# Decode-state precompute of a hybrid decoder layer: from the vector engine to GpSimd

**Profiler page.** The page is one execution under the profiler, slowest core; times in us unless marked ns, Lnnn a source line. Parts: engine busy times, 40 slices in busy tenths (PEclk is TensorE's granted clock), DMA queues, the critical chain, the costliest instruction groups (busy, mean ns, idle before and its releaser), DMA issues.

```text
span 1067.5 us, 15169 instructions; the slowest of 8 cores (1055.2 to 1067.5 us)
## 1 busy us (share of the span) xinstructions
PE 871.8 (82%) x5016; PEld 846.3 (79%) x5016; DVE 613.0 (57%) x839; ACT 436.5 (41%) x548; POOL 230.7 (22%) x579
## 2 busy tenths in 40 slices
PE   2678876997997887697889998877788979989784
PEld 1678876997997877687889898777778869989674
DVE  0453468488394477224947647457633775858545
ACT  3121256075383333123817656252211753717523
POOL 5121011121130033100424212004210332323100
PEclk9899898998998898888999999989888989999987
DMA  9987635786646289763888777329966487887522
GB/s 260 264 164 181 154 80 157 174 207 168 163 121 192 83 169 263 220 140 79 207 188 194 201 159 197 118 80 263 185 170 146 88 227 160 208 187 197 162 74 106
DMA packets 149437, 180.31 MB, mean 169 GB/s; under 512 B 3568, under 2 KB 108784, under 8 KB 149360
## 3 DMA queue, kind: packets, MB, share of 16 engines
q0 software_dynamic: 141024, 159.67, 63.7%
q1 hardware_dynamic: 8336, 19.66, 6.3%
HBM read 169.87 MB, written 9.81 MB: 168 GB/s over the span
## 4 chain that ended last, share of the span: by engine, by line
PE 52%; DVE 24%; issue 9%; ACT 8%; DMA 5%; POOL 2%; DVEq 1%; ACTq 0%; POOLq 0%
PE PS L271 28%; PE PS L285 21%; DVE SCR L296 12%; ACT SCR L290 6%; DMA WS<-w_in 5%; DVE SCR L293 4%; DVE R L293 3%; DVE GB L293 2%; PE PS L407 2%; POOL WS L248 1%; DVEq L781 1%; POOL INVC L319 1%; ACT GB L290 1%; DVE H L296 1%; DVE DROW L296 1%
## 5 line engine op out<-in xcount | busy, mean ns | idle before, releaser
L271 PE MATMUL PS<-H,WS 128*128 128x344 f32 x2688 | 447.6, 328 | 26.9 <-ACT SCR L290 13.2
L271 PEld LDWEIGHTS PS<-H,WS 128*128 128x128 f32 x2688 | 439.5, 194 | 32.8 <-issue 32.6
L296 DVE SCALAR_TENSOR_TENSOR SCR<-SCR,VEC 128x688 f32<-128x688 f32 (+1 forms) x288 | 265.0, 929 | 92.1 <-ACT SCR L290 75.1
L290 ACT ACTIVATE SCR<-PS 128x688 f32<-128x688 f32 x180 | 130.5, 734 | 228.3 <-PE PS L271 147.1
L293 DVE TENSOR_TENSOR R<-PS,R 128x688 f32<-128x688 f32 x96 | 80.6, 871 | 165.3 <-PE PS L285 84.0
L290 ACT ACTIVATE SCR<-SCR,VEC 128x688 f32<-128x688 f32 x144 | 139.1, 966 | 72.7 <-DVE SCR L293 53.5
L285 PE MATMUL PS<-GB,WS 128*128 128x344 f32 x720 | 129.0, 344 | 45.8 <-ACT SCR L290 36.8
L285 PEld LDWEIGHTS PS<-GB,WS 128*128 128x128 f32 x720 | 126.0, 208 | 48.8 <-issue 48.8
L271 PE MATMUL PS<-GB,WS 128*128 128x344 f32 x720 | 124.2, 328 | 17.1 <-DVE R L293 17.1
L271 PEld LDWEIGHTS PS<-GB,WS 128*128 128x128 f32 x720 | 117.7, 193 | 20.2 <-issue 20.2
L285 PE MATMUL PS<-H,WS 128*128 128x344 f32 x576 | 110.8, 361 | 26.9 <-DVE H L296 24.7
(11 more groups left out here) (59 smaller groups left out, 392.0 us busy)
## 6 DMA issues: line engine op xcount, KB each, us to landing
WS<-w_up POOLq DMA_DIRECT2D x66, 1024.0 KB, 8.6
WS<-w_down POOLq DMA_DIRECT2D x12, 2048.0 KB, 9.9
WS<-w_in POOLq DMA_DIRECT2D x36, 512.0 KB, 14.9
WS<-w_out POOLq DMA_DIRECT2D x6, 2048.0 KB, 10.5
WS<-w_gate POOLq DMA_DIRECT2D x6, 2048.0 KB, 9.9
WS<-w_down POOLq DMA_DIRECT2D x6, 1536.0 KB, 7.9
WS<-w_in POOLq DMA_DIRECT2D x3, 2048.0 KB, 9.8
R<-xT SPq DMA_DIRECT2D x2, 2752.0 KB, 26.4
```

Source lines behind the costliest of these rows:

```text
L271: ins = e.matmul(o, l, r_, start=st, stop=sp)
L290: P.op("act", (lambda e: e.activation(out=out, in_=in_, func=func, **kw)), r=r, w=w)
L296: P.op("dve", (lambda e: e.scalar_tensor_tensor(out=out, in0=in0, scalar=scalar, in1=in1, op0=op0, op1=op1)), r=r, w=w)
```

**Timings so far.**

| what | value |
|---|---|
| time, median of 2 runs | 1092.35 us (1070.24 and 1114.46) |
| profiled execution, own time | 1069.04 us |
| profiled execution, span | 1067.5 us |
| granted clock, mean over cores | 0.922 to 0.929 |
| PE busy | 871.8 us (82%) |
| DVE busy | 613.0 us (57%), 839 instructions |
| ACT busy | 436.5 us (41%) |
| POOL busy | 230.7 us (22%), 579 instructions |
| chain that ended last | PE 52%, DVE 24%, issue 9%, ACT 8%, DMA 5%, POOL 2% |

**Computes.**

```python
def causal_dwconv(z, prev, w, b):
    T = z.shape[1]
    ext = jnp.concatenate([prev.astype(z.dtype), z], axis=1)
    y = sum(ext[:, k:k + T] * w[k] for k in range(CONV_K)) + b
    return y, ext[:, -(CONV_K - 1):]
...
    # pool_mix: means over the last 2, 4, 8 or 16 rows, minus the row itself
    cs = jnp.cumsum(ext.astype(jnp.float32), axis=1)
...
    r = r + jnp.concatenate([y_pool, y_conv], axis=-1) @ w_out
    h2 = rmsnorm(r, g_ffn)
    up, ffn_new = causal_dwconv(h2 @ w_up, ffn_prev, ffn_conv_w, ffn_conv_b)
    a, v = jnp.split(up, 2, axis=-1)
    r = r + (jax.nn.silu(a) * v) @ w_down
```

**Modification.** All 52 pieces are issued to GpSimd. The fused multiply-add of the convolution pieces becomes a multiply in place on the second state row (`SCs[:, 1]`, `SFs[:, 1]`) and an add. As `SCs[:, 1]` no longer holds the input afterwards, the output row `ncs[:, 0]` is copied from the input in memory, early, as `nfs[:, 0]` was before.

```diff
         P.dma("sp", "semO", lambda e: e.dma_start(out=nfs_d[:, 0, :, :], in_=sf_d[:, 1, :, :]))
+        P.dma("sp", "semO", lambda e: e.dma_start(out=ncs_d[:, 0, :, :], in_=sc_d[:, 1, :, :]))
...
+            def ptt(out, in0, in1, op, r, w):
+                P.op("pool", (lambda e: e.tensor_tensor(out=out, in0=in0, in1=in1, op=op)), r=r, w=w)
+
+            def pts(out, in0, col, r, w):
+                P.op("pool", (lambda e: e.tensor_scalar(out=out, in0=in0, scalar1=vcol(col), scalar2=1.0,
+                                                        op0=ALU.mult, op1=ALU.mult)), r=r, w=w)
+
             def p_pools():
-                P.op("dve", lambda e: e.tensor_copy(out=PACC[:, :, :], in_=SPs[:, 14, :, :]), r=["SPs"],
-                     w=["PACC"])
-                P.op("dve", lambda e: e.tensor_copy(out=POOLS[:, 0, :], in_=PACC[:, 0, :]), r=["PACC"],
-                     w=[("POOLS", 0)])
+                pcopy(PACC[:, :, :], SPs[:, 14, :, :], r=["SPs"], w=["PACC"])
+                pcopy(POOLS[:, 0, :], PACC[:, 0, :], r=["PACC"], w=[("POOLS", 0)])
...
                 def p_g(g=g, rows=rows):
                     for rw in rows:
-                        P.op("dve", (lambda e, rw=rw: e.tensor_tensor(out=PACC[:, :, :], in0=PACC[:, :, :],
-                                                                      in1=SPs[:, rw, :, :], op=ALU.add)),
-                             r=["PACC", "SPs"], w=["PACC"])
-                    P.op("dve", (lambda e, g=g: e.tensor_copy(out=POOLS[:, g, :], in_=PACC[:, g, :])),
-                         r=["PACC"], w=[("POOLS", g)])
+                        ptt(PACC[:, :, :], PACC[:, :, :], SPs[:, rw, :, :], ALU.add, r=["PACC", "SPs"],
+                            w=["PACC"])
+                    pcopy(POOLS[:, g, :], PACC[:, g, :], r=["PACC"], w=[("POOLS", g)])
...
             def p_s(c):
-                P.op("dve", (lambda e: e.tensor_scalar(out=BASES[:, c, :], in0=SFs[:, 0, c, :],
-                                                       scalar1=vcol(FW + c), scalar2=None, op0=ALU.mult)),
-                     r=["SFs", "VEC"], w=[("UPS_base", c)])
-                stt(BASES[:, c, :], SFs[:, 1, c, :], vcol(FW + 44 + c), BASES[:, c, :], ALU.mult, ALU.add,
-                    r=["SFs", "VEC", ("UPS_base", c), ("UPS", c)], w=[("UPS_base", c)])
+                pts(BASES[:, c, :], SFs[:, 0, c, :], FW + c, r=["SFs", "VEC"], w=[("UPS_base", c)])
+                pts(SFs[:, 1, c, :], SFs[:, 1, c, :], FW + 44 + c, r=["SFs", "VEC"], w=[("UPS", c)])
+                ptt(BASES[:, c, :], BASES[:, c, :], SFs[:, 1, c, :], ALU.add,
+                    r=[("UPS_base", c), ("UPS", c)], w=[("UPS_base", c)])
...
-            out_dma(ncs_d[:, 0, :, :], SCs[:, 1, :, :], ["SCs"])
```

More of the change, by code:

```diff
@@ L363, in p_s @@
-            def p_s(c):
-                P.op("dve", (lambda e: e.tensor_scalar(out=BASES[:, c, :], in0=SFs[:, 0, c, :],
-                                                       scalar1=vcol(FW + c), scalar2=None, op0=ALU.mult)),
-                     r=["SFs", "VEC"], w=[("UPS_base", c)])
-                stt(BASES[:, c, :], SFs[:, 1, c, :], vcol(FW + 44 + c), BASES[:, c, :], ALU.mult, ALU.add,
-                    r=["SFs", "VEC", ("UPS_base", c), ("UPS", c)], w=[("UPS_base", c)])
+                pts(BASEC[:, j, :], SCs[:, 0, j, :], CW + j, r=["SCs", "VEC"], w=[("CHS_base", j)])
@@ new lines, in p_c @@
+                pts(SCs[:, 1, j, :], SCs[:, 1, j, :], CW + 4 + j, r=["SCs", "VEC"], w=[("SC1", j)])
+                ptt(BASEC[:, j, :], BASEC[:, j, :], SCs[:, 1, j, :], ALU.add,
+                    r=[("CHS_base", j), ("SC1", j)], w=[("CHS_base", j)])
+            def p_s(c):
+                pts(BASES[:, c, :], SFs[:, 0, c, :], FW + c, r=["SFs", "VEC"], w=[("UPS_base", c)])
+                pts(SFs[:, 1, c, :], SFs[:, 1, c, :], FW + 44 + c, r=["SFs", "VEC"], w=[("UPS", c)])
+                ptt(BASES[:, c, :], BASES[:, c, :], SFs[:, 1, c, :], ALU.add,
+                    r=[("UPS_base", c), ("UPS", c)], w=[("UPS_base", c)])
```

**After the run.** Change in run time: +1.9%.

| | before | after |
|---|---|---|
| time, median | 1070.01 us (10 runs) | 1093.39 us (11 runs) |
| ratio after / before | | 1.0194, 95% interval 1.0155 to 1.0233 |
| profiled execution, own time | 1069.04 us | 1087.82 us |
| profiled execution, spans of the cores, median | 1065.1 us | 1084.6 us |
| feed-forward stage of tile 0, median of 8 cores | 193.9 us | 211.4 us |

The kernel became 1.9% slower (1.6 to 2.3%).

What follows compares the result with a forecast made beforehand. The vector engine was taken to bound tile 0's feed-forward part, with TensorE the bound after the change; 1069 - 22 (pieces removed) + 3 (late copies of saved columns) = 1050 us, range 1043 to 1072.

Steps and rivals of the forecast that it cites:

- The gain that was forecast: Feed-forward part of tile 0: without the small pieces on the vector engine TensorE becomes the bound, saving 21.9 us.
- the price on GpSimd: Nine instructions a channel pair at 0.33 to 0.4 us; late copies of saved columns give back 2 to 5 us.
- GpSimd's idle time: Tile 0's feed-forward: 4.18 us idle each period before the next copy of saved columns, about 3.0 us in the shorter period.
- The other side: GpSimd instructions take 0.8 us, 7.2 us a pair; 17 pairs wait about 2.5 us each, about 1110 us; slower chance 0.06.
- within 2%: Whole kernel: time after the change within 2% of the time before, chance 0.52.
- The added store from memory to memory: Store of old conv state: moves 32 KB, replaces one of the same size and costs nothing.

**Why the prediction failed.**

- **The gain that was forecast is real.** The prediction said that the vector engine, held up 1.38 us a channel pair by the pieces, bounds the feed-forward stage of tile 0 (from the first matmul of its first up-projection to the first matmul of its last down-projection), and that taking them away is worth 21.9 us. With the pieces left out altogether the stage fell from 193.9 to 171.8 us, 22.1 us.
- **The step that failed is the price on GpSimd**: "I estimate 0.33 to 0.4 us an instruction ... or 3.0 to 3.6 us a pair. So up to 0.6 us a pair may come back ... some 2 to 5 us in all." Against the kernel without pieces, 39.6 us came back (171.8 to 211.4 us). The plain price was not too low: an add takes 0.22 us and a multiply 0.28 us, and the nine of a pair about 2.6 us in a row. But beside a vector instruction that reads two operands from SBUF each lasts until that one ends: an add 0.85 us and a multiply 0.97 us. The vector engine runs four such passes and a product in each pair. In one period of the changed kernel the nine instructions took 4.7 us, and two copies before them 1.75 us instead of some 0.4 us. A pair took 6.9 us where GpSimd issued no weight transfer, 8.3 us with one and 9.1 us with two, where it was 6.2 us before and TensorE needs 5.06 us.
- **The main cause of the measured outcome** is this hold, together with the place of the pieces in GpSimd's queue ahead of the weight issues and of the copies that the next passes need. On the slowest core the vector engine waited 43.8 us for these copies in the stage, where it had waited 0.3 us before. The size of each part shows in three numbers. With the pieces' instructions replaced by write-only memsets of 0.285 us in the same places, which are not held, the stage took 187.6 us in place of 211.4. With memsets of 0.11 us it took 174.5 us. With none it took 171.8 us. So of the 39.6 us, about 23.8 us are the hold of the added instructions, 13.1 us the queue that nine unheld instructions of such a length make, and 2.7 us their mere number. Taken together with the gain of 22.1 us this leaves +17.5 us in the stage, and 19.5 us in the median span.
- **What the split doesn't separate** is the hold of the copies of saved columns. Of 87 such copies in the stage, 6 lasted over 0.5 us before the change, when small pieces stood between the vector engine's passes, 36 after it, 33 with the memsets of 0.285 us and 21 without pieces (means of the eight cores). Some of the 13.1 us may therefore be the price of held copies behind a long queue; how much stays open.
- **The counter-proof**: with the same 163 instructions on GpSimd, but run in the projections, where the vector engine stands idle or adds one operand from PSUM, none was held (0.283 us at most for 16 columns), the stage took 171.1 us, and the kernel 0.9794 of before (0.9688 to 0.9899). What was wrong with the change was its timing against the other engine, not its direction.
- **GpSimd's idle time was no measure of its room.** The prediction set 4.18 us of idle time in a period against 3 to 3.6 us of new work. That idle time was the very time in which the vector engine runs its passes: of the 4.18 us, from 227.06 to 231.24 us before the change, 3.7 us lay beside the four passes that began at 227.56 us. Nor was it there in each period, as the prediction had it: in the next one a weight issue of 0.87 us fell in, and the longest idle time was 2.70 us.
- **It could have been read before.** The kernel before has the two lengths, too. By tile, its copies of saved columns (ns, minimum/median/maximum):

```profile
L300 POOL COPY SCR<-UPL x132: 178/184/943, 119.9 to 989.0; 128x2 f32<-128x2 f32 x132
L300 POOL COPY UPL<-SCR x132: 184/272/909, 137.6 to 990.4; 128x2 f32<-128x2 f32 x132
```

  A copy of two columns that takes 0.18 us and at times 0.94 us, the length of a vector pass, asks for an explanation before work is sent to that engine.
- **The other side was in part the right one, at too small a chance.** The prediction's way to a slower kernel was instructions of 0.8 us each that make every pair wait for GpSimd, about 1110 us; it gave 6 chances in 100 to a kernel over 2% slower. The wait came, but for a reason that it did not name, and not for all instructions: in the stage some 55 of the 163 on a core lasted over 0.5 us, three a pair, or five with the copies, because only five vector instructions run in a pair. That the measured ratio, 1.0194, lies just inside "within 2%", the likeliest of its three outcomes, is luck: the prediction meant a kernel a little faster.
- The added store from memory to memory cost nothing that shows: it stands in the kernel without pieces too, whose stages of tiles 0 and 1, 171.8 and 172.8 us, agree with the 171.8 us of tile 1 before the change.
- The Trainium skill bears on this in "SBUF — State Buffer", section "Who interferes with whom": a vector instruction with two SBUF inputs contends with a GpSimd instruction that reads SBUF, not with one that only writes it. The traces agree on both halves: the pieces were held to 0.85 and 0.97 us, the memsets stayed at 0.285 us. The same page of the Trainium skill says in "SBUF: two separate sides" that whichever starts first keeps the port for its whole instruction and the other "fully blocks". For GpSimd's side the trace agrees, as a held instruction's length followed the pass (0.97 us beside 688 columns, 0.61 us beside 344). A delay of the vector engine's passes does not show: four took 3.86 us before, beside an idle GpSimd, and after, with a GpSimd instruction let in at the end of each.

**What to carry to other kernels.**

Before moving small work to GpSimd, look at what the vector engine does at that moment. If it reads two operands from SBUF, count for every GpSimd instruction that reads SBUF the length of one vector instruction, not its own, add what else stands in its queue, such as the issues of transfers, and compare the sum for a period with the time that the bounding engine needs for it. Send such work into stretches where the vector engine is idle, or reads PSUM, or is at work on something short. One piece a pair instead of three cost nothing in the middle third of tile 1 (41.5 us with eight pieces and without), but 3.6 us in the first third. No run here put the pieces behind the small copies that the next pair waits for; I would expect that to help, since the vector engine's waits were for these copies.

**What the runs showed of the hardware that was not expected.**

- GpSimd gets about one SBUF-reading instruction in for each vector instruction with two SBUF inputs: 0.84 to 0.97 us beside passes of 0.97 us, 0.48 to 0.61 us beside passes of 0.61 us. All 728 of its long instructions in the stage ended within 0.184 us of the end of a vector instruction.
- A GpSimd memset is not held beside the same passes: 0.285 us for 128x224, 0.11 us for 128x16 (medians).
- GpSimd's plain lengths at 16 columns are close to the vector engine's: multiply 0.28 us against 0.23, add 0.22 against 0.175.
- A vector add of 688 columns with one operand in PSUM held none of 74 GpSimd instructions beside it.
